# Fourth feed-forward block: high weights against high and low rows in one 512-column matmul, VectorE adding the two halves of each bank

### What is the reference?

```
def swiglu(h, wi, wo):
    g, u = jnp.split(h @ wi, 2, axis=-1)
    return (jax.nn.silu(g) * u) @ wo
...
        return t + 0.5 * g * swiglu(modulate(rms(t), sh, sc), wi, wo)
```

### What does the change do?

Only the fourth FFN is changed. For each 128 x 128 block, high weights now multiply high and low rows side by side: one matmul of 512 columns (the high rows give columns 0 to 255 of the bank, the low rows 256 to 511), and then low weights by high rows, 256 columns, into the first half. So two matmuls take the place of three, over the same number of columns. The bank's two halves must then be added. For the gate, VectorE adds them with a `tensor_reduce` into `stage_y[:, jj, 256:512]`, and ScalarE's silu reads that; for the linear tile a second `tensor_reduce` writes `stage_raw[:, jj, 256:512]`, which the gated product reads after a wait for that same sum. In the second product the residual update is done twice, once with each half, the second waiting for the first. The low part of the activation goes to the second half of `act_hi`. Both reductions read the bank as pairs (n, n+256): `rearrange("p (a n) -> p n a", a=2)`.

```
+ [ScalarE, chunks]
+                        if f == 3:
+                            act.wait_ge(gate_added, 2 * i + jj + 1)
+                            src = stage_y[:, jj, NT:2 * NT]
+                        else:
+                            act.wait_ge(tile_used, t + 1 + 4 * i)
+                            src = bank[2 * jj][:, 0:w]
+                        nc.scalar.activation(stage_raw[:, jj, 0:w], src, ACT.Silu).then_inc(silu_done, 1)
...
+ [VectorE, rows_out]
+                        if stage == "wo3":
+                            link(update(m, 0, bank[4 + m % 4][:, 0:NT], gate(m, 0)))
+                            ins = update(m, 0, bank[4 + m % 4][:, NT:2 * NT], gate(m, 0))
...
+ [VectorE, chunks]
                         split(t + AHEAD, i, 4)
+                        if f == 3:
+                            dve.wait_ge(tile_used, t + 1 + 4 * i)
+                            nc.vector.tensor_reduce(stage_y[:, jj, NT:2 * NT],
+                                                    bank[2 * jj][:, :].rearrange("p (a n) -> p n a", a=2), AX_X, ALU.add
+                                                    ).then_inc(gate_added, 1)
                         split(t + 1 + AHEAD, i, 4)
...
+                        if f == 3:
+                            dve.wait_ge(tile_used, t + 2 + 4 * i)
+                            nc.vector.tensor_reduce(stage_raw[:, jj, NT:2 * NT],
+                                                    bank[2 * jj + 1][:, :].rearrange("p (a n) -> p n a", a=2), AX_X,
+                                                    ALU.add).then_inc(linear_added, 1)
+                            dve.wait_ge(linear_added, 2 * i + jj + 1)
+                            dve.wait_ge(silu_done, j + 1)
+                            linear = stage_raw[:, jj, NT:2 * NT]
...
+                        low = act_hi[:, 2 * i + jj, NT:2 * NT] if f == 3 else act_lo[:, 2 * i + jj, 0:w]
...
+ [TensorE]
+            def wide_passes(to, s, block_at, both, hi, first, last):
+                cut = slice(block_at * P, (block_at + 1) * P)
+                nc.tensor.matmul(to[:, :], w_hi[:, s, cut], both, start=first, stop=False, skip_group_check=True)
+                return nc.tensor.matmul(to[:, 0:NT], w_lo[:, s, cut], hi, start=False, stop=last, skip_group_check=True)
```

More of the change, by code:

```diff
@@ L259, in program @@
         hi_ready = sem("hi_ready")
+        gate_added = sem("gate_added")
+        linear_added = sem("linear_added")
         lo_ready = sem("lo_ready")
@@ L1395, in rows_out @@
                         dve.wait_ge(tile_used, RING[stage] + per * (m + 1))
-                        for half in range(len(halves)):
-                            ins = update(m, half, bank[4 + m % 4][:, half * NT:(half + 1) * NT], gate(m, half))
+                        if stage == "wo3":
+                            link(update(m, 0, bank[4 + m % 4][:, 0:NT], gate(m, 0)))
+                            ins = update(m, 0, bank[4 + m % 4][:, NT:2 * NT], gate(m, 0))
+                        else:
+                            for half in range(len(halves)):
+                                ins = update(m, half, bank[4 + m % 4][:, half * NT:(half + 1) * NT], gate(m, half))
                         ins.then_inc(x_done, 1)
@@ L1432, in chunks @@
                             batch_store(f"wi{f}")
[L1433 to L1435 removed]
+                        if f == 3:
[6 more added lines that the diff above has]
+                            linear = stage_raw[:, jj, NT:2 * NT]
+                        else:
+                            dve.wait_ge(silu_done, j + 1)
+                            dve.wait_ge(tile_used, t + 2 + 4 * i)
+                            linear = bank[2 * jj + 1][:, 0:w]
+                        nc.vector.tensor_tensor(stage_y[:, jj, 0:w], stage_raw[:, jj, 0:w], linear,
                                                 ALU.mult).then_inc(a_ready, 1)
@@ L1439, in chunks @@
                         dve.wait_ge(act_hi_ready, j + 1)
-                        nc.vector.tensor_tensor(act_lo[:, 2 * i + jj, 0:w], stage_y[:, jj, 0:w],
+                        low = act_hi[:, 2 * i + jj, NT:2 * NT] if f == 3 else act_lo[:, 2 * i + jj, 0:w]
+                        nc.vector.tensor_tensor(low, stage_y[:, jj, 0:w],
                                                 act_hi[:, 2 * i + jj, 0:w].bitcast(F32), ALU.subtract
@@ L2121, in passes, with wide_product @@
                 return nc.tensor.matmul(to, w_lo[:, s, cut], hi, start=False, stop=last, skip_group_check=True)
+            def wide_passes(to, s, block_at, both, hi, first, last):
+                cut = slice(block_at * P, (block_at + 1) * P)
+                nc.tensor.matmul(to[:, :], w_hi[:, s, cut], both, start=first, stop=False, skip_group_check=True)
+                return nc.tensor.matmul(to[:, 0:NT], w_lo[:, s, cut], hi, start=False, stop=last, skip_group_check=True)
+            def wide_product(to, t, i=0, per=0):
+                pe.wait_ge(lo_ready, split_at(t) + 1 + per * i)
+                for k in range(KC):
+                    ins = wide_passes(to, t % R, k, H[:, 0, :, k, :], h_ap(0, k, "L"), k == 0, k == KC - 1)
+                ins.then_inc(tile_used, 1)
             def product(to, t, halves, i=0, per=0):
@@ L2273, in steps @@
                             ins.then_inc(mem_sums, 1)
-                        product(bank[AHEAD], t0 + AHEAD, halves)
+                        if f == 3:
+                            wide_product(bank[AHEAD], t0 + AHEAD)
+                        else:
+                            product(bank[AHEAD], t0 + AHEAD, halves)
                         return
                     for q in range(4):
-                        product(bank[q], t0 + q, halves, i, 4)
+                        if f == 3:
+                            wide_product(bank[q], t0 + q, i, 4)
+                        else:
+                            product(bank[q], t0 + q, halves, i, 4)
                         if q == 1 and hosts(f) and isinstance(i, int) and i <= hosts(f):
@@ L2299, in row @@
                             j = KC * kk + k
-                            ins = passes(to[:, cut], t % R, k, act_hi[:, j, cut], act_lo[:, j, cut], j == 0, j == FC - 1)
+                            if f == 3:
+                                ins = wide_passes(to, t % R, k, act_hi[:, j, :], act_hi[:, j, 0:NT], j == 0, j == FC - 1)
+                            else:
+                                ins = passes(to[:, cut], t % R, k, act_hi[:, j, cut], act_lo[:, j, cut], j == 0, j == FC - 1)
                             if j == sums_at:
```

10 lines of the change are left out of this document (5 added, 5 removed).

### What did one profiled run look like?

One profiled execution on the slowest core, in us unless ns is written; L12 is line 12 of the kernel. 1 busy time (PEld: TensorE's weight loads), 2 busy tenths in 40 slices (PEclk: granted clock), 3 DMA queues, 4 the chain that ended last, 5 costly groups with the idle time before them and its releaser, 6 DMA issues.

```text
span 2777.5 us, 47960 instructions
## 1 busy us (share of the span) xinstructions
PE 2699.3 (97%) x16264; PEld 2304.1 (83%) x16264; DVE 1903.7 (69%) x3808; ACT 1221.6 (44%) x1999; POOL 158.6 (6%) x126
## 2 busy tenths in 40 slices
PE   6999999989999999999998999999999999999999
PEld 4887888757888888888887799997998998888888
DVE  6877336576877536877348765557699999677765
ACT  5222225365422224222236654466454555445444
POOL 0000003200100001000012000000250000000000
PEclk9999999999999999999999999999999999999999
DMA  7555332212455433554332255642566555677754
GB/s 279 183 190 190 104 106 77 84 61 69 159 182 182 152 107 107 204 190 176 105 107 69 84 173 183 226 162 82 170 223 194 183 184 190 222 242 239 243 195 137
DMA packets 144849, 445.38 MB, mean 160 GB/s; under 512 B 16080, under 2 KB 44880, under 8 KB 144208
## 3 DMA queue, kind: packets, MB, share of 16 engines
q1 hardware_dynamic: 112896, 409.51, 43.5%
q10 hardware_dynamic: 31824, 34.09, 3.5%
HBM read 428.33 MB, written 15.20 MB: 160 GB/s over the span
## 4 chain that ended last, share of the span: by engine, by line
PE 79%; DVE 12%; issue 3%; ACT 3%; DVEq 1%; DMA 1%; SPq 0%; POOL 0%; ACTq 0%
PE bank L2119 21%; PE bank L2121 20%; PE bank L2120 20%; PE bank L2700 12%; DVE spread L1968 4%; DVE w_lo L1262 2%; DVE spread L1964 1%; PE bank L2347 1%; DVEq L1968 1%; PE bank L2442 1%; PE bank L2527 1%; PE bank L2169 1%; ACT w_hi L696 1%; DMA ada_start<-w_stream_dram 1%; PE bank L2546 1%
## 5 line engine op out<-in xcount | busy, mean ns | idle before, releaser
L2119 PE MATMUL bank<-H,w_hi 128*128 128x256 f32 (+1 forms) x3344 | 1102.8, 330 | 8.7 <-DVE w_lo L1262 5.3
L2121 PE MATMUL bank<-H,w_lo 128*128 128x256 f32 (+1 forms) x3344 | 1078.1, 322 | 0.0
L2120 PE MATMUL bank<-H,w_hi 128*128 128x256 f32 (+1 forms) x3344 | 1077.9, 322 | 0.0
L1262 DVE TENSOR_TENSOR w_lo<-raw,w_hi 128x1024 fp32r<-128x1024 f32 x605 | 739.7, 1229 | 395.0 <-ACT w_hi L696 394.3
L696 ACT ACTIVATE w_hi<-raw 128x1024 fp32r<-128x1024 f32 x628 | 660.0, 1052 | 231.2 <-PE bank L2121 192.4
L2119 PEld LDWEIGHTS bank<-H,w_hi 128*128 128x128 f32 x3344 | 636.7, 190 | 82.9 <-issue 21.3
L2120 PEld LDWEIGHTS bank<-H,w_hi 128*128 128x128 f32 x3344 | 637.2, 191 | 51.8 <-issue 4.3
L2121 PEld LDWEIGHTS bank<-H,w_lo 128*128 128x128 f32 x3344 | 636.7, 190 | 49.1
L1417 DVE SCALAR_TENSOR_TENSOR part<-ada_side,cs,part 128x512 f32<-128x512 f32 x420 | 288.4, 746 | 2.0 <-DMA ada_side<-w_stream_dram 2.0
L2119 PE MATMUL bank<-act_hi,w_hi 128*128 128x512 f32 (+1 forms) x770 | 267.4, 347 | 0.0
L2121 PE MATMUL bank<-act_hi,w_lo 128*128 128x512 f32 (+1 forms) x770 | 266.9, 347 | 0.0
(11 more groups left out here) (245 smaller groups left out, 2469.4 us busy)
## 6 DMA issues: line engine op xcount, KB each, us to landing
raw<-w_stream_dram SPq DMA_DIRECT2D x636, 512.0 KB, 3.4
ada_side<-w_stream_dram SPq DMA_DIRECT2D x120, 512.0 KB, 4.0
gelu_scratch<-gelu ACTq DMA_DIRECT2D x108, 128.0 KB, 1.7
gelu_in<-gelu_scratch ACTq DMA_DIRECT2D x108, 128.0 KB, 3.4
ada_start<-w_stream_dram SPq DMA_DIRECT2D x16, 512.0 KB, 13.7
bias<-bias_in_dram ACTq DMA_DIRECT2D x1, 3072.0 KB, 10.7
X<-x_in_dram SPq DMA_DIRECT2D x1, 2048.0 KB, 10.2
mem<-mem_in_dram SPq DMA_DIRECT2D x1, 1024.0 KB, 6.9
```

Of the source, the lines that this page charges most:

```text
L1262: nc.vector.tensor_tensor(w_lo[:, s, :], raw[:, s, :], w_hi[:, s, :].bitcast(F32), ALU.subtract).then_inc(lo_ready, 1)
L2119: nc.tensor.matmul(to, w_hi[:, s, cut], hi, start=first, stop=False, skip_group_check=True)
L2120: nc.tensor.matmul(to, w_hi[:, s, cut], lo, start=False, stop=False, skip_group_check=True)
L2121: return nc.tensor.matmul(to, w_lo[:, s, cut], hi, start=False, stop=last, skip_group_check=True)
```

### How fast was the old version?

| | |
|---|---|
| Median of three runs | 2780.92 us (2778.14 to 2781.52) |
| The profiled execution's own time | 2779.32 us |
| Span of its trace | 2777.5 us |
| PE busy | 2699.3 us (97%) |
| PEld, DVE, ACT busy | 2304.1, 1903.7, 1221.6 us |
| Mean granted clock of TensorE | 0.997 of full speed |
| Fourth FFN in the trace | about 1594 to 1788 us |

### Faster or slower?

The kernel now needs 1.2% more time.

The change made the kernel slower: 2814.78 us median (2813.81 to 2815.32) against 2780.21 us before (four runs of each, one more of the kernel before than in the table ahead), a ratio of 1.0121 with an interval of 1.0108 to 1.0135. The profiled execution took 2814.65 us, its span is 2812.9. I had said 2812 (2799 to 2833).

A forecast was written before the change was run, and what follows sets the result against it. TensorE was taken to bound the kernel before, the ScalarE-VectorE handoffs (7.23 us a chunk) after. +33.6 - 2.1 + 0.5 = +32.0 on 2779.3 gave 2811.3; with the median 1.6 above the profiled execution, 2812 us, range 2799 to 2833.

The forecast's parts named there:

- What bounds the kernel: Fourth FFN: TensorE sets the time before, 5.76 us a chunk; after, ScalarE-VectorE handoffs at 7.23 exceed TensorE's 5.55.
- the ring: First product's loop: ScalarE and VectorE hand work to and fro, 7.23 us a chunk after the change; 4.21 seen before.
- the chunks written out: First product's chunks outside the loop, with some faster handoffs: 6.90 us a chunk after the change.
- The reduction's price: VectorE's two sums a chunk: 0.684 us each; each 0.1 us enters 42 times, 4.2 us.
- two rules that pull apart: VectorE's stepped PSUM read: cacheline rule points towards 2841 us; baseline-mode rule, one result a cycle, stays at 2812.
- the rival of cheap reductions: Both sums: about 0.42 us each if only the 256 results counted, total 2801 us; chance 0.05.
- The second product: Fourth FFN's output rows: 7.63 us instead of 7.92, seven rows save 2.1 us; only the last doubled update costs, 0.5.
- The sum: Fourth FFN: +33.6 to the second row's start, -2.1 for seven rows, +0.5 last update, +32.0 us in all.
- TensorE's busy time: Sign in the first product: PE about 77% busy between 1610 and 1765 us, idle on low parts.
- The clock: Rival: clock falls in TensorE's new waits; half speed for half the loop adds 39 us, 2851; chance 0.02.
- The faster rival: TensorE stays the bound over 504 blocks: 6.7 us saved less 0.5, 6.2 us faster, 2775 us; chance 0.03.
- the block's saving: TensorE's 128 x 128 block in the fourth FFN: 0.3467 us instead of 0.360, 0.0133 less.

The follow-up runs named there:

- e2: Changed kernel with VectorE's gate sum moved ahead of the low part of tile t+3; 2778.36 us, 0.9993 of the kernel before.
- e3: Changed kernel with both sums moved ahead of the low part that stood before each; 2777.99 us, 0.999 of the kernel before.
- e7: Changed kernel with the low part of tile t+4 put behind the gated product, gate sum not moved; 2777.39 us, 0.9985 of the kernel before.
- e1: Changed kernel with the first product put back as before, only the second product in the wide form; 2781.61 us, 1.0001 of the kernel before.
- e8: The kernel of e3 run once more for its trace; 2778.24 us in one execution.
- e10: The kernel of e7 run again in more rounds; 2776.67 us, 0.9986 of the kernel before.

### Why was the prediction right?

- **What bounds the kernel.** TensorE before, the ring after. Shown: the waits turned round as said, and with the order mended in three ways (e2, e3, e7) the loss is gone.
- **The ring.** 7.23 us a chunk said, 7.26 measured; 6.90 for the chunks written out, 6.98 and 7.07 measured. The steps were right one by one, but the next high part came 0.32 us after the silu where I had 0.26. Silu's record is 0.42 us long with its input in SBUF and was 0.36 to 0.38 with the bank; that this is the reason is argued, no run varies it alone.
- **The reduction's price.** 0.684 said, 0.683 measured. Of the two rules that pull apart, the one of the Trainium skill on VectorE's baseline mode (VectorE: DVE Perf Modes, Mode 1x) is what the trace shows for the steps: 256 elements apart in PSUM at no cost. The Trainium skill's rule on cachelines (Advanced Engine Details and Errata, Memory Cachelines) names matmuls, and no run here shows it for those; VectorE's read does not follow it. A reduction's time does not go by its results: 64 elements read took 0.22 us and 512 took 0.683, about 1.04 ns for each one read, which is what the elementwise low part and product pay for each result (1.225 us at 1024, 0.425 at 256). That also answers the rival of cheap reductions. The plain copies of ScalarE that the prediction sets beside L1156 stand in no row there; the trace of before has 0.595 to 0.599 us for them, so the comparison holds.
- **The second product.** 7.63 us a row said, 7.62 to 7.63 in the change. This is luck in part: with the same matmuls most of the kernels above have 7.78, and the seven rows would then have saved 1.0 instead of 2.1 us. The doubled update is hidden but for the last, as said; two take 1.00 us with the chained wait, 0.52 more than one. TensorE waits only at the start, 2.60 us for the last low part of an activation and 0.58 for the second row's first tile, as in the forecast's sum.
- **The sum.** +32.0 said for the FFN, 33.0 found. The last gated product was due at 1760.8, 1761.7 with the shift from before the FFN, and came at 1762.51: 0.25 of it from the first two chunks, 0.5 from nineteen at 0.025 more. The rest of the total, 0.9 before and 1.5 behind, is no part of the change, and the forecast had no term for it: 2811.3 said for the profiled execution, 2814.65 measured, 0.9 + 1.0 + 1.5 more.
- **TensorE's busy time.** I had given 77% between 1610 and 1765 as a sign; it is 129.76 of 155 us, 84%. The 77% are 5.55 of 7.23 us, that is starts; a record of a matmul lasts 0.28 or 0.40 us where starts are 0.12 or 0.23 apart, so after the last matmul of each tile the busy time runs on into the wait. The sign was worked out wrongly, the waits themselves were there.
- **The clock.** It stayed at 1.00 in every window of the changed kernel's FFN, so that rival did not come in. That a fall can come here is shown by e1.
- **The faster rival.** I had 6.2 us for it if TensorE stayed the bound. The order was the cause, but the gain with a better one is less: FFNs 2.4 to 2.9 us shorter in the traces of e2, e3, e7, e8 and e10, 3.4 us in the median of e10. The mis-sized term is the block's saving: 0.0067 us in those kernels for the most part, not 0.0133, so 504 x 0.0067 = 3.4 less of it, which leaves 2.8. It hardly touched the forecast, where TensorE waits in `wi3`.

### What carries over to other kernels?

Two engines that hand work to each other have a speed of their own; find it where the bound engine lets them run free (here 4.21 us against 5.76), and add each new operation where it stands in their written orders. An operation that goes between two handoffs costs its own time and that of everything queued ahead of it, though both engines look half idle. When a change makes the bound engine faster and its helpers' chain longer, work out the chain first, then move independent work (here a weight tile's low part) out of the handoff before giving the change up.

### What did the runs show of the hardware?

A pair of matmuls of 512 and 256 columns with their weight loads has two rates, and one kernel can have both in the same product. TensorE in the changed kernel, around its last wait:

```profile
1764.65 0.40 PE L2153 MATMUL bank<-act_hi,w_hi 128*128 128x512 f32 x1
...
1766.06 0.40 PE L2153 MATMUL bank<-act_hi,w_hi 128*128 128x512 f32 x1
...
1767.16 0.49 PE L2153 MATMUL bank<-act_hi,w_hi 128*128 128x512 f32 x1 [0.58 <-DVE w_lo L1268]
...
1767.62 0.40 PE L2153 MATMUL bank<-act_hi,w_hi 128*128 128x512 f32 x1
...
1768.66 0.39 PE L2153 MATMUL bank<-act_hi,w_hi 128*128 128x512 f32 x1
```

From 1764.65 to 1766.06 four blocks take 1.41 us, 0.353 each. Behind the wait at 1767.16, from 1767.62 to 1768.66, three take 1.04, 0.347, and it stays so for seven rows of 7.63 us. In e2 the rate changes the other way, inside `wi3`, at the delay of 0.04 us:

```profile
1650.69 0.39 PE L2153 MATMUL bank<-H,w_hi 128*128 128x512 f32 x1
...
1651.73 0.43 PE L2153 MATMUL bank<-H,w_hi 128*128 128x512 f32 x1
...
1652.12 0.40 PE L2153 MATMUL bank<-H,w_hi 128*128 128x512 f32 x1
...
1653.18 0.40 PE L2153 MATMUL bank<-H,w_hi 128*128 128x512 f32 x1
```

Three blocks take 1.04 us up to 1651.73 and 1.06 from 1652.12 on, and over the stretches of 127 blocks before and 214 behind it is 0.3467 and 0.3534 each. Then two waits at the start of `wo3` put it back to 0.347. The other kernels with wide matmuls in `wo3` have 7.78 or 7.77 a row (0.353), but for e2, which has 7.63 too. In e3 and e8 the 502 blocks behind the one wait are all at 0.353. That the rate can change at a wait and then stays is shown; what in the wait picks it is open. Over the whole FFN it is worth 0.0067 x 504 = 3.4 us.
